# A fifth and a sixth weight slot in the FFN stage of a diffusion-transformer layer on eight cores

### What is the reference?

```python
D_MODEL = 2048
D_FF = 5632

def swiglu(h, w_g, w_u, w_d):
    return (jax.nn.silu(h @ w_g) * (h @ w_u)) @ w_d

    # in layer():
    x = x + g_a * mix
    h = rms_norm(x, norm_f) * (1.0 + sc_f) + sh_f
    x = x + g_f * swiglu(h, w_g, w_u, w_d)
    # in reference():
    y = rms_norm(x, final_norm)
```

### What does the change do?

The rotation of slots becomes a list. A fifth slot is added ahead of the FFN stage, in the place of `sgr` (a gate buffer of the mixer, last read before the last output projection). A sixth is added between `ffn_up(0)` and `ffn_down(0)`, in the place of `xnn`, the normalised rows. For that, the squares that `ffn_down` only computes for their sum no longer go to `xnn`, but to two small scratch tiles. A new slot is put into the list at the position whose turn is next, so that the next load goes to it without waiting for a matmul.

```diff
         wrot = [0]
+        wlist = [0, 1, 2, 3]
 
         def wload(parts, s=None):
             if s is None:
-                s = wrot[0] % 4
-                wrot[0] += 1
+                s = wlist[wrot[0] % len(wlist)]
+                wrot[0] = (wrot[0] + 1) % len(wlist)
             for src, off in parts:
                 ne = src.shape[1]
                 DMA("pool", wsl[s][:, off:off + ne], src, wsem[s], [], [wbuf[s]])
             return wsl[s], wbuf[s]
+
+        def wadd(name, kb, old):
+
+            wsl.append(r(name, kb, [128, 4096], BF16))
+            wbuf.append(Buf())
+            wsem.append(K.dsem(name))
+            K.inherit([wbuf[-1]], old)
+            wlist.insert(wrot[0], len(wsl) - 1)
...
-                    ACT(xnn[t % 2][:, ns], x1[:, t, ns], AF.Square, [x1b[t][n]], [st4b[t], xnnb[t % 2]], accum_out=st4[:, t, n:n + 1])
+                    ACT(junk[t % 2][:], x1[:, t, ns], AF.Square, [x1b[t][n]], [st4b[t], junkb[t % 2]], accum_out=st4[:, t, n:n + 1])
...
+        junk = [r(f"junk{i}", 52 + i, [128, 512], BF16) for i in range(2)]
+        junkb = [Buf(), Buf()]
+        K.inherit(junkb, [gstb] + flat(tAb))
+        wadd("wsl9", 69, flat(sgrb))
         for b in range(3):
             tl = None
             if b == 0:
                 tl = tail_steps(2)
                 next(tl)
             ffn_up(b, tl)
+            if b == 0:
+                wadd("wsl10", 57, xnnb)
             ffn_down(b)
             y_out(b)
```

### What does the profiler show before the change?

How to read it: one execution, slowest core, us unless ns; L and a number is a source line. 1 busy time by engine, 2 the same in 40 slices (tenths; PEclk the granted TensorE clock), 3 DMA queues, 4 the chain that set the end, 5 groups by cost and what they waited for, 6 DMA issues and landing times.

```text
span 3935.1 us, 51585 instructions; the slowest of 8 cores (3923.7 to 3935.1 us)
## 1 busy us (share of the span) xinstructions
PE 3415.9 (87%) x19355; PEld 1743.1 (44%) x19697; DVE 1090.8 (28%) x2593; ACT 751.2 (19%) x1498; POOL 219.9 (6%) x417
## 2 busy tenths in 40 slices
PE   2488777787788888799899899999998999989997
PEld 2244544573355555344344344444443444434443
DVE  1255333312555555512212222210012010120012
ACT  3122544463211221101111111110000000000000
POOL 0000000000000000000000000000000000000000
PEclk9788989899999999899999999999999999999998
DMA  9756434422222222699998998999899988899886
GB/s 213 133 108 109 86 63 80 87 58 44 54 46 48 56 46 46 140 187 177 199 180 172 200 184 145 206 178 152 147 155 199 173 153 148 150 216 168 153 145 134
DMA packets 99348, 525.29 MB, mean 133 GB/s; under 512 B 11744, under 2 KB 35232, under 8 KB 39968
## 3 DMA queue, kind: packets, MB, share of 16 engines
q0 software_dynamic: 61392, 422.60, 62.5%
q1 hardware_dynamic: 37712, 99.37, 7.7%
HBM read 902.53 MB, written 41.98 MB: 240 GB/s over the span
## 4 chain that ended last, share of the span: by engine, by line
PE 70%; DMA 13%; DVE 8%; issue 5%; ACT 3%; DVEq 1%; SPq 0%; ACTq 0%; POOL 0%; POOLq 0%
PE pbk L295 69%; DMA sb_wsl<-w_mod 2%; DMA sb_wsl<-w_ba 2%; DMA sb_wsl<-w_u 2%; DMA sb_wsl<-w_g 2%; PE pbk L298 1%; DMA sb_xsl<-x 1%; DMA sb_qtab<-rope 1%; DVE sb_nw L313 1%; DMA sb_wsl<-w_out 1%; DVE sb_ut L313 1%; DVE sb_ont L310 1%; DVE sb_stt L1185 1%; ACT sb_pT L302 1%; DVE sb_ssq L325 1%
## 5 line engine op out<-in xcount | busy, mean ns | idle before, releaser
L295 PE MATMUL pbk<-sb_hT,sb_wsl 128*128 128x512 bf16 x7132 | 1623.6, 386 | 68.4 <-DMA sb_wsl<-w_g 19.0
L295 PEld LDWEIGHTS pbk<-sb_hT,sb_wsl 128*128 128x128 bf16 x7296 | 720.9, 99 | 936.4 <-issue 124.0
L295 PE MATMUL pbk<-sb_wsl,sb_hT 128*128 128x256 bf16 (+1 forms) x2658 | 483.8, 332 | 37.7 <-ACT sb_hT L302 11.3
L295 PE MATMUL pbk<-sb_wsl,sb_hid 128*128 128x512 bf16 x2070 | 454.1, 379 | 2.2
L295 PEld LDWEIGHTS pbk<-sb_wsl,sb_hT 128*128 128x128 bf16 x2688 | 263.1, 101 | 174.7 <-issue 73.1
L313 DVE TENSOR_TENSOR sb_hid<-pbk,sb_su 128x512 bf16<-128x512 f32 x132 | 91.1, 691 | 818.2 <-PE pbk L295 818.2
L295 PEld LDWEIGHTS pbk<-sb_wsl,sb_hid 128*128 128x128 bf16 x2112 | 206.6, 98 | 249.2
L302 ACT ACTIVATE sb_pT<-pbk 128x512 bf16<-128x512 f32 x416 | 222.8, 603 | 66.7 <-PE pbk L295 63.8
L302 ACT ACTIVATE sb_su<-pbk 128x512 bf16<-128x512 f32 x132 | 78.8, 597 | 807.6 <-PE pbk L295 807.6
L313 DVE TENSOR_TENSOR sb_tB<-pbk,sb_bcg 128x512 f32<-128x512 f32 x96 | 66.1, 688 | 498.0 <-PE pbk L295 498.0
L295 PE MATMUL pbk<-sb_qT,sb_kT 128*128 128x512 bf16 (+1 forms) x389 | 137.2, 376 | 67.3 <-ACT sb_pT L302 65.6
(11 more groups left out here) (135 smaller groups left out, 2034.0 us busy)
## 6 DMA issues: line engine op xcount, KB each, us to landing
sb_wsl<-w_in POOLq DMA_DIRECT2D x84, 1024.0 KB, 11.7
sb_wsl<-w_g POOLq DMA_DIRECT2D x66, 1024.0 KB, 10.7
sb_wsl<-w_u POOLq DMA_DIRECT2D x66, 1024.0 KB, 11.1
sb_wsl<-w_d POOLq DMA_DIRECT2D x60, 1024.0 KB, 10.1
sb_wsl<-w_mod POOLq DMA_DIRECT2D x48, 1024.0 KB, 8.8
sb_wsl<-w_ba POOLq DMA_DIRECT2D x24, 1024.0 KB, 12.7
sb_wsl<-w_br POOLq DMA_DIRECT2D x24, 1024.0 KB, 12.9
sb_wsl<-w_out POOLq DMA_DIRECT2D x24, 1024.0 KB, 12.4
```

What stands on the lines that cost most here:

```text
L295: K.op("pe", lambda: nc.tensor.matmul(out, lhsT=lhsT, rhs=rhs, start=start, stop=stop), reads, writes)
```

### What were the times without the change?

| what | before |
|---|---|
| timed run to compare with | 3949.32 us |
| profiled execution | 3936.19 us |
| span of the slowest core | 3935.1 us |
| spans of the 8 cores | 3923.7 to 3935.1 us |
| PE busy | 3415.9 us (87%) |
| DVE, ACT, POOL busy | 28%, 19%, 6% |
| TensorE clock granted, mean | 0.953 of full speed |
| DMA bytes of the core | 525.29 MB, mean 133 GB/s |

### Did it help?

New time over old: 0.9931, so faster.

The changed kernel takes 3924.56 us (median), 0.9931 of the kernel before, with a 95% interval of 0.9917 to 0.9946: about 27 us less. The ratio compares executions of the two kernels taken side by side, 3949.32 to 3953.92 us before and 3920.62 to 3932.38 us after; here and in every later ratio the long ones, as described above for the kernel before, are left out on both sides. The forecast was 3916 us, in a range of 3898 to 3945 us.

A forecast was written before the change was run, and what follows sets the result against it. TensorE was taken as the limit nearly everywhere, losing time only in three DMA-full bursts. Savings of 7 + 11 + 11 = 29 us, counted as 27, from 3949.32 timed and 3936.19 profiled gave 3916 us, range 3898 to 3945 us.

The forecast's parts named there:

- TensorE is the limit elsewhere, so only the bursts can give something: Feed-forward stage: TensorE busy 199.05 of 200 us between 2600 and 2800 us; time lost only in three DMA-full stretches.
- The burst is what starves it, not four slots as such: Entry, second and third block: 13.8, 12.5 and 13.5 us idle where store and residual reload run beside weight loads.
- One slot is worth about 7 us a turn, two nearly all of it: Second and third block: two new slots, worth up to 14 us each, take 10 to 12 us of waits each.
- The entry of the stage gains 7 us from its one slot: Entry of the feed-forward stage: one new slot, one more piece in hand, saves 7 us.
- 35.7 us of waits are the most that can be saved: Feed-forward stage: all waits for w_g and w_u, 19.0 + 16.7 = 35.7 us, cap the saving.
- The rival, by which a longer weight queue keeps the store and the reload waiting and the deficit is only shifted: Bursts: nothing won, eight cores disturb each other, ending at about 3955 us; no chance of its own given.
- the sum of 29 us: Whole stage: savings of 7 us at the entry and 11 us at each of the two later boundaries.
- 29 less 2 us for waits that remain: Whole stage: 27 us counted of 29, as a filled slot presses harder on the burst and some waits may remain.

### Why was the prediction right, and which term was mis-sized?

The main cause: in the kernel before, TensorE ran short of weights only while a 4 MB store and the 4 MB reload of the residual ran beside the weight loads. There each 1 MB piece of weights landed together with one of the store or the reload, every 9.4 us at the second block, and TensorE works one in 6.9. Two more full slots carry it over that stretch. The second block went from 468.9 to 456.7 us and the third, with the tail, from 491.4 to 479.3 us (medians of eight cores), 24.3 of the 27.0 us that the three blocks became shorter; the timed gain is 27 us (ratio 0.9931, 0.9917 to 0.9946). With both slots added only behind the first up-projection, TensorE was busy in all of the second block, which then took 455.8 us. So 13.1 us were to be had at that turn, and the change took 12.2 of them.

- **TensorE is the limit elsewhere, so only the bursts can give something.** Right. After the change the store and the reload at the second block go by with TensorE busy 92.77 of 95 us instead of 82.51, at the same DMA load (1.01 busy, 209 GB/s; before 1.02, 212 GB/s).
- **The burst is what starves it, not four slots as such.** With four slots and only the reload held until later in the block, the same turns became 9.2 and 8.5 us shorter, and the whole kernel took 0.9945 of the time before (0.9931 to 0.9960). So most of the waits come from two transfers that fall together; slots and a later reload are two cures for it.
- **One slot is worth about 7 us a turn, two nearly all of it.** Right in kind and close in size. With the fifth slot alone the two turns gained 6.7 and 6.3 us, with both 12.2 and 12.1 us; 11 us each had been counted. The second block stood 13.1 us above its 455.8 without waits with four slots, 6.4 us with five and 0.9 us with six: about one piece of 6.9 us for each slot, until nothing is left.
- **The entry of the stage gains 7 us from its one slot.** This is the term that was mis-sized: 2.7 us were measured (479.1 to 476.4 us), 4.7 us in the run that had the fifth slot alone, with the same program there. With no new slot until the first down-projection the first block took 478.6 us and the total was no worse (0.9927). What was left out of the term is that the slot has to be full when the burst begins: the first load into it goes out only 18 us ahead of the 4 MB store of the last projection and lands 2.7 us behind that store's issue. When the slot was added 45 us ahead of the store, in the middle of the output projection, the first block took 471.8 us, 7.3 us less than before: the size that had been forecast, for a slot that had time to fill. That execution had its cores up to 89 us apart, against 17 with the change, so the size is less sure than the direction. The forecast also named 4 MB each way at the later two stretches alone; the entry has the same reload behind its store, and holding it back made the first block 7.3 us shorter with four slots.
- **35.7 us of waits are the most that can be saved.** As a rule this step was wrong, though the total stayed below it and it did no harm. On the slowest core the waits for w_g and w_u fell by 19.4 us and the stage by 27.0. A part of the other 7.6 us is the speed of the matmuls behind a wait: at the turn to the second block 367 matmuls took 82.51 us before (224.8 ns each), and 424 took 92.77 us after (218.8 ns), which is 2.2 us over the 367; at the third block 339 took 76.52 us before against 399 in 87.09 us, 2.5 us in the same way. The granted clock of these stretches went from 0.98 to 1.00. Where the last 2.9 us lie is not shown.
- **The rival, by which a longer weight queue keeps the store and the reload waiting and the deficit is only shifted.** It did not happen at the two turns: from the store's first issue to the landing of the reload's last piece it took 81.6 us before and 82.0 after, at the third block 90.0 and 90.8. At the entry it did in part, 96.6 and 101.1 us, and no engine waited for that reload.

The two errors went opposite ways, 4.3 us too much at the entry and 2.3 us too little at the turns, so that the sum of 29 us stood close to the measured 27. That the 27 us of the forecast, 29 less 2 us for waits that remain, is the measured number is luck in part. The time of 3916 us came out 9 us low for another reason: it is the middle between two starting times that lie 13 us apart (3949.32 and 3936.19 us).

The Trainium skill's page "Perfetto Trace Analysis" (Optimization Strategy) says that the same gap repeating on an engine that should be saturated can mean too little room for the next tile. The trace agrees in part: the gaps of 1.9 to 2.9 us per piece at the second block went away with more room, but with the same room and a later reload most of them went too (the block's waits fell from 9.8 to 2.5 us). The Trainium skill's page "DMA: Bandwidth & Descriptors" (Issuing engines are not separate DMA queues) says that transfers issued from different engines run on the same 16 DMA engines and interleave; the trace agrees, as weight loads issued by GpSimd took 26.4 us to land (median of w_g, 2990 to 3060 us, before) beside the transfers that SyncE issued, and 8.7 us between 3100 and 3300 us, without them.

### What carries over to other kernels?

Where an engine waits only in short stretches, find what else uses the DMA engines there; buffer slots are then worth up to the time of one piece each per burst, here 6.3 to 6.7 us for the first added slot of 1 MB and 5.5 to 5.8 for the second, if they are full when the burst begins and as long as waits are left. Moving the rival transfer out of the burst is the other cure, and here it brought most of the same gain without any memory (the blocks became 25.0 us shorter together, against 27.0). The two together were not tried. A new buffer should come into a rotation early enough to fill, yet not ahead of the last reader of its place: on a queue that issues in order, one load that waits holds back all behind it (27.96 us without an issue, and 14.3 us of waits, in the run that added the slot too early).

### What had not been expected

**The landing time of a w_g or w_u piece doubled while the kernel became faster.** The page's list of DMA issues after: tile and source, queue, operation, count, KB each, median us from issue to landing.

```profile
sb_wsl<-w_g POOLq DMA_DIRECT2D x66, 1024.0 KB, 20.9
sb_wsl<-w_u POOLq DMA_DIRECT2D x66, 1024.0 KB, 20.3
sb_wsl<-w_d POOLq DMA_DIRECT2D x60, 1024.0 KB, 10.2
```

Before it was 10.7, 11.1 and 10.1 us. With two more slots a piece is issued up to two pieces (13.8 us) earlier, and while the slots are being refilled behind a burst, it is under way together with more others. In the first block the time to landing of w_g rose to 30.8 us before and was back at 10.5 with the eleventh piece; after, with one new slot, it rose to 39.3 us and was back at 10.5 with the eighteenth. For w_d, with the slots full, it is what it was, and the piece simply lies ready longer. A longer time to landing is then no sign of trouble; the wait of the reader is.

**A wait can cost more than it lasts.** Weight loads of TensorE before, behind a wait of 2.93 us for w_g at the turn to the second block:

```profile
3013.02 0.14 PEld L295 LDWEIGHTS pbk<-sb_hT,sb_wsl 128*128 128x128 bf16 x2 [3.39 <-issue]
3013.43 0.15 PEld L295 LDWEIGHTS pbk<-sb_hT,sb_wsl 128*128 128x128 bf16 x1 [0.28 <-issue]
3013.86 0.15 PEld L295 LDWEIGHTS pbk<-sb_hT,sb_wsl 128*128 128x128 bf16 x1 [0.28 <-issue]
...
3016.31 4.85 PEld L295 LDWEIGHTS pbk<-sb_hT,sb_wsl 128*128 128x128 bf16 x23 [0.17 <-issue]
```

Up to 3016.31 they come 0.43 us apart, and then 23 of them in 4.85 us, 0.21 us apart: half the rate, 1.2 instead of 2.4 GHz, and the granted clock between 3012.80 and 3016.20 us is 0.50. So the 32 matmuls of this piece took 8.61 us instead of 7.07. It is not the price of every wait: the pieces behind the next four, of 2.54, 2.70, 1.88 and 1.93 us, ran at full rate. The Trainium skill's page "TensorE: Matmul & The Clock Gate" (Part 1: The HAM clock gate) names these two levels; the trace agrees with its 0.43 and 0.21 us.
